# Output stage of a hybrid retention and state space layer: first weights loaded and scaled in the stage before, last products placed between the last pass's blocks

## The chip, the cores and the metric

The kernel runs on the 8 cores of one Trainium2 chip. Each core computes one batch element; nothing is exchanged between cores. The metric is device time in microseconds of the slowest core. Three runs of the kernel before took 2416.24, 2463.01 and 2537.84 us, median 2463.01.

## The reference, cut to what matters

A latent stream of 2048 tokens by 1024 features passes a retention branch and a state space branch, each ending in 2048 features per token. The part that the change touches is the merge and the end:

```python
o_ret = (yr * jax.nn.silu(g_ret)) @ p['w_ret_o']        # yr normed, times ret_gn_w
o_ssd = (ys * p['ssd_norm_w']) @ p['w_ssd_o']
g_r, g_s = jnp.split(gates, 2, axis=-1)                 # gates: 2048 columns of h @ w_in
out = (jax.nn.sigmoid(g_r) * o_ret + jax.nn.sigmoid(g_s) * o_ssd) @ p['w_out']
x_new = x + gate_l * rmsnorm(out, p['norm_post'])
```

## The kernel before

Five stages follow each other; `join` (line 125) makes every engine wait for the others between them. Each engine has an order of instructions of its own, written out by hand, and waits on semaphores; waiting, it holds up all that stands behind in its order.

**State space stage (`stage_s`, line 936).** Eight groups of 256 features. For group G, 16 steps c follow a backward scan of 17 steps; in steps c the next group is projected and convolved (tiles `raw`, `acc`), so in group 7, the last, `raw`, `acc` and the projection weights `wz` lie free. PE computes decay exponents, scores and outputs, ACT exponentiates and evacuates, DVE masks, scales and gates, POOL weights the inputs of the forward state (`fwd_x`). SP loads the rows of exponents four steps at a time (`quad`, line 1037; two quads ahead) and stores the results (`y_store`, line 1048) to `ysT_scr`; at the end it waits until stores 62 and 63 have landed (line 1070).

**Output stage (`stage_o`, line 1570).** Eight passes n: 0 to 3 are the 256-column quarters of the retention branch, 4 to 7 those of the state space branch. A pass has four token blocks tb of 512 tokens, each with two halves f of 128 features: unit u = 8n + 2tb + f, 64 in all. A unit is 8 matmuls of the gate (line 1638, step `og`), a sigmoid on ACT (1684, `sg`), 16 matmuls of the branch (1646, `oo`) and a product on DVE (1708 or 1712, `om`). Passes 4 to 7 add the product to `mT` on POOL (1745, `madd`). PE's unit u waits for `om` of u-2.

The branch weights reach `wo[n % 2]` through two staging tiles: SP loads `wst` in pieces of 256 KB (`w_stage`, 1597), ACT scales each by the norm's weight into `wo` (`weights`, 1662, two ACTIVATEs a piece, `wcast`). The pieces of pass n+1 stand in ACT's order behind the sigmoids of block 0 (pieces 0 to 3) and block 1 (4 to 7) of pass n; those of pass 0 stand ahead of everything. The inputs `yB` come in four loads of 2 MB (`y_load`, 1590). SP's order is: y load 0, the eight pieces of pass 0, y loads 1 to 3, `Gt`, then the pieces of pass 1. POOL loads the gate weights `wg` (`gate_weights`, 1730), those of passes 0 and 1 first.

**Last products.** After all units come 16 tiles t of 128 tokens: 16 matmuls (1657, `of_mm`), two squares with row sums on ACT (1696, `fsq`), their sum on DVE (1719, `fsum`), a root on ACT (1698, `frt`), its reciprocal on DVE (1723, `frc`), a scaling on DVE from PSUM (1727, `scl`), the addition of x on POOL (1753, `res`) and a store by SP (1624). Tile t may overwrite its banks once `scl` of t-2 is done. SP loads the x tiles into `yB` (1621).

## Time and profile before

| | value |
|---|---|
| median of three runs | 2463.01 us |
| the profiled execution | 2436.96 us |
| its span, core 7, the slowest | 2435.9 us |
| spans of the other cores | 2398.9 to 2427.0 us |
| PE busy | 1977.2 us (81%) |
| DVE, ACT, POOL busy | 1396.6, 1070.8, 618.1 us |
| mean granted TensorE clock, core 7 | 0.888 |

The times are of one execution and of its slowest core. All times in the rows count from the start of the span. The output stage fills the last 461 us of it. PE's busy time in a stretch says how much of it was matmuls; the releaser behind a row says which instruction ended the idle time ahead of it; a granted clock of 1.00 is 2.4 GHz, 0.50 is 1.2 GHz.

### The profile page before, as it was taken

Reading aid. Unit: us, or ns where it says so; the run is one execution under the profiler, and the core shown is the slowest. Engines: PE = TensorE matmul, PEld = TensorE weight load, DVE = VectorE, ACT = ScalarE, POOL = GpSimd, SP = SyncE. Lnnn points to the kernel's source line nnn. Section 1 sums busy time; section 2 is a strip of 40 time slices with the busy share of each in tenths; the row PEclk is TensorE's granted clock in tenths of the full one; section 3 lists DMA queues with packets and bytes.
Section 4 is the critical chain, followed back from the end, with each engine's and each line's share of the span. In section 5 each row is a group of like instructions: output and inputs, shape, how many; then the busy total and the mean of one; then the engine's idle time right before and its main releaser. Section 6 shows DMA issues by size and latency. Waiting matters only on the chain.

```text
span 2435.9 us, 37514 instructions; the slowest of 8 cores (2398.9 to 2435.9 us)
## 1 busy us (share of the span) xinstructions
PE 1977.2 (81%) x11496; PEld 993.9 (41%) x11496; DVE 1396.6 (57%) x1891; ACT 1070.8 (44%) x1886; POOL 618.1 (25%) x616
## 2 busy tenths in 40 slices
PE   7827998989988567978878786868788638999996
PEld 7813444444434333434434343434344313444442
DVE  0163555445446447888989797989889731111125
ACT  0122535434344244665656465656656532323223
POOL 0001233333333213232232323232322200002225
PEclk9858999998889878988989797979889668999999
DMA  5372203113010221101111111111010045464142
GB/s 149 115 158 67 31 18 57 22 29 51 18 31 16 46 49 18 20 18 24 23 24 22 22 24 24 18 24 22 18 24 15 11 104 160 108 152 113 43 162 114
DMA packets 161920, 131.84 MB, mean 54 GB/s; under 512 B 40210, under 2 KB 152850, under 8 KB 161299
## 3 DMA queue, kind: packets, MB, share of 16 engines
q1 hardware_dynamic: 93090, 97.86, 12.9%
q0 software_dynamic: 68640, 31.59, 11.2%
q8 instruction: 101, 1.65, 0.3%
q14 instruction: 89, 0.73, 0.1%
HBM read 134.27 MB, written 26.74 MB: 66 GB/s over the span
## 4 chain that ended last, share of the span: by engine, by line
PE 59%; DVE 14%; issue 11%; ACT 7%; DMA 3%; POOL 2%; SPq 1%; DVEq 1%; ACTq 0%; POOLq 0%
PE ps_all L1087 9%; PE ps_all L1646 8%; PE ps_all L379 7%; PE ps_all L368 5%; PE ps_all L1638 4%; PE ps_all L1111 3%; PE ps_all L195 3%; PE ps_all L1109 3%; DVE s_acc L1381 2%; PE ps_all L1096 2%; PE ps_all L401 2%; DVE s_Ms L1391 2%; DMA s_wst<-w_ret_o 1%; DVE s_hT L254 1%; DVE s_Tb L1435 1%
## 5 line engine op out<-in xcount | busy, mean ns | idle before, releaser
L1381 DVE SCALAR_TENSOR_TENSOR s_acc<-s_raw,s_vecs,s_acc 128x2308 f32<-128x2308 f32 (+1 forms) x128 | 331.8, 2593 | 5.7 <-DVE s_acc L1378 0.5
L1087 PE MATMUL ps_all<-s_hT,s_wxS 128*128 128x512 bf16 (+1 forms) x1216 | 288.2, 391 | 35.8 <-POOLq L129 17.0
L379 PE MATMUL ps_all<-s_wR,s_hT 128*128 128x512 bf16 x1088 | 266.5, 400 | 8.9 <-ACT s_Gs L543 8.7
L1522 POOL TENSOR_TENSOR s_xwf<-s_XB,s_wall 128x256 bf16<-128x256 bf16 x136 | 156.5, 1151 | 452.9 <-PE ps_all L1192 452.7
L1646 PE MATMUL ps_all<-s_yB,s_wo 128*128 128x512 bf16 x1024 | 233.4, 381 | 22.6 <-ACT s_wo L1671 22.6
L1087 PEld LDWEIGHTS ps_all<-s_hT,s_wxS 128*128 128x128 bf16 x1216 | 122.2, 105 | 165.7 <-issue 64.7
L1257 ACT ACTIVATE s_Dec<-ps_all 128x512 f32<-128x512 f32 x256 | 147.2, 596 | 79.6 <-PE ps_all L1111 74.9
L379 PEld LDWEIGHTS ps_all<-s_wR,s_hT 128*128 128x128 bf16 x1088 | 108.8, 102 | 140.4 <-issue 57.8
L1522 POOL TENSOR_TENSOR s_xwb<-s_XB,s_wall 128x256 bf16<-128x256 bf16 x136 | 104.9, 782 | 227.7 <-ACT s_XB L1312 147.5
L1646 PEld LDWEIGHTS ps_all<-s_yB,s_wo 128*128 128x128 bf16 x1024 | 100.7, 98 | 145.9 <-issue 26.7
L1391 DVE TENSOR_TENSOR s_Ms<-ps_all,s_Dec 128x1024 bf16<-128x1024 f32 x128 | 155.6, 1215 | 0.3 <-issue 0.3
L1270 ACT ACTIVATE s_raw<-ps_all 128x512 f32<-128x512 f32 (+1 forms) x152 | 85.2, 561 | 126.4 <-PE ps_all L1087 126.3
L1638 PE MATMUL ps_all<-s_hT,s_wg 128*128 128x512 bf16 x512 | 124.3, 387 | 19.8 <-DMA s_wg<-w_in 11.2
L589 ACT ACTIVATE s_yn<-ps_all,s_nmr,s_rstd 128x512 f32<-128x512 f32 x64 | 46.3, 773 | 200.8 <-DVE s_nmr L711 200.8
L1708 DVE TENSOR_TENSOR s_mT<-ps_all,s_sg 128x512 bf16<-128x512 f32 x32 | 22.0, 691 | 190.6 <-PE ps_all L1646 160.4
L368 PE MATMUL ps_all<-s_hT,s_wR 128*128 128x512 bf16 x512 | 126.2, 398 | 4.5 <-ACT s_KT L534 4.5
L1096 PE MATMUL ps_all<-s_hT,s_wzS 128*128 128x512 bf16 x512 | 126.4, 396 | 3.2 <-issue 1.3
L1684 ACT ACTIVATE s_sg<-ps_all 128x512 f32<-128x512 f32 x64 | 37.6, 591 | 192.6 <-PE ps_all L1638 192.6
L677 DVE COPY s_yT<-ps_all 128x512 bf16<-128x512 bf16 x64 | 27.2, 425 | 159.7 <-PE ps_all L467 159.7
L1400 DVE TENSOR_TENSOR s_gi<-ps_all,s_ecs 128x512 bf16<-128x512 f32 x128 | 87.5, 683 | 38.8 <-PE ps_all L1134 38.5
L1109 PE MATMUL ps_all<-s_negm,s_identb 128*128 128x512 bf16 x256 | 104.5, 408 | 0.9 <-ACT s_Dec L1257 0.8
L1111 PE MATMUL ps_all<-s_ER,s_EL 15*128 15x512 bf16 x256 | 105.1, 410 | 0.0
(210 smaller groups left out, 3806.8 us busy)
## 6 DMA issues: line engine op xcount, KB each, us to landing
s_wst<-w_mod SPq DMA_DIRECT2D x12, 1024.0 KB, 6.2
...
s_wR<-w_in POOLq DMA_DIRECT2D x8, 1024.0 KB, 13.6
yrT_scr<-s_yT SPq DMA_DIRECT2D x32, 256.0 KB, 2.3
s_wxS<-w_in POOLq DMA_DIRECT2D x32, 256.0 KB, 4.4
...
s_yB<-yrT_scr SPq DMA_DIRECT2D x4, 2048.0 KB, 15.9
s_wst<-w_ret_o SPq DMA_DIRECT2D x32, 256.0 KB, 2.9
```

Of the source, the lines that this page charges most:

```text
L368: ins = pe.matmul(ps, lhsT=wR["kq".index(kind)][:, kc, t * 128:(t + 1) * 128], rhs=hT[:, kc, 256 + b * 512:768 + b * 512], start=(kc == 0) ...
L379: ins = pe.matmul(ps, lhsT=hT[:, kc, tt * 128:(tt + 1) * 128], rhs=wR[2 if kind == "v" else 3][:, kc, :], start=(kc == 0), stop=(kc == 7))
L1087: ins = pe.matmul(ps[:, 0:w], lhsT=wx[k % 2][:, kc, :], rhs=hT[:, kc, t0:t0 + w], start=(kc == 0), stop=(kc == 7))
L1096: ins = pe.matmul(ps, lhsT=wz[:, kc, fc * 128:(fc + 1) * 128], rhs=hT[:, kc, 256 + blk * 512:768 + blk * 512], start=(kc == 0), stop=(kc = ...
L1109: pe.matmul(bank(d), lhsT=identb[:], rhs=negm[:, d, :], start=True, stop=False)
L1111: pe.matmul(bank(d).rearrange("p (r i) -> p r i", r=4), lhsT=EL[32 * d:32 * d + 15, m % 2, o:o + 128], rhs=ER[32 * d:32 * d + 15, m % 2, : ...
L1257: act.activation(out=Dec[c % 2][:, d, :], in_=bank(d), func=AF.Exp).then_inc(*ct.step("Dec", g, c, d))
L1381: dve.scalar_tensor_tensor(out=acc[:, u:2308], in0=raw[k % 2][:, u + kk:2308 + kk], scalar=wk, in1=acc[:, u:2308], op0=ALU.mult, op1=ALU.a ...
L1391: dve.tensor_tensor(out=Ms[c % 2][:].rearrange("p d r i -> p (d r) i"), in0=bank(4)[:, 0:128].unsqueeze(1).broadcast_to([128, 8, 128]), in ...
L1522: return pool.tensor_tensor(out=out[:].rearrange("p (r q) -> p r q", q=64), in0=XB[g % 2][:, t, 0:256].rearrange("p (r q) -> p r q", q=64) ...
L1638: ins = pe.matmul(bank(2 + u % 2), lhsT=wg[n % 2][:, kc, f * 128:(f + 1) * 128], rhs=hT[:, kc, 256 + tb * 512:256 + (tb + 1) * 512], start ...
L1646: ins = pe.matmul(bank(u % 2), lhsT=wo[n % 2][:, kc, f * 128:(f + 1) * 128], rhs=yB[:, tb, kc, :], start=(kc == 0), stop=(kc == 15))
```

## The change

In group 7 of the state space stage SP loads the branch weights of pass 0 in four pieces of 512 KB into `raw`, ahead of quad 30; ACT scales them into `wo0`, which lies in `acc`, four ACTIVATEs each after steps 6, 8, 10 and 12 (`first_weights`); POOL loads the gate weights of pass 0 into `wz` after its last `fwd_x`. `raw`, `acc` and `wz` therefore live on through the output stage. There, SP issues the four y loads first and the pieces of pass 1 behind them; `Gt` is loaded only when all weights are scaled, since the staging tiles now lie in it. ACT and POOL first wait for stores 62 and 63. The 16 last tiles are cut up: tiles 0 to 3 stand behind block 1 of pass 7, 4 to 7 behind block 2, 8 to 15 behind block 3. ACT's root and DVE's reciprocal are replaced by two POOL instructions (`last_root`: a TENSOR_SCALAR, and a TENSOR_TENSOR with pow and -0.5); POOL adds x for tile t-1 behind the root of tile t; ACT's squares of tile t wait for `fsum` of t-2. The output tiles `oF` lie in `raw`. The x loads of block tb+1 stand ahead of the stores of block tb. The rest of the diff, not shown, is semaphore names and the moved allocations. The core of it:

```diff
@@ -1059,6 +1057,11 @@
...
+            if g == 7 and c == 2:
+                sp.wait_ge(*ct.at("conv", 7, 3))
+                for q in range(4):
+                    sp.dma_start(out=raw[q // 2][:, q % 2 * 1024:q % 2 * 1024 + 1024].rearrange("p (a b) -> p a b", b=256),
+                                 in_=w_ret_o_d.rearrange("(kc p) n -> p kc n", p=128)[:, q * 4:q * 4 + 4, 0:256]).then_inc(*ct.slot("wod", q, q))
...
@@ -1325,6 +1328,15 @@
...
+        def first_weights(q):
+
+            act.wait_ge(*ct.landed("wod", q))
+            for j in range(4):
+                kc = q * 4 + j
+                ins = act.activation(out=wo0[:, kc, :], in_=raw[q // 2][:, q % 2 * 1024 + j * 256:q % 2 * 1024 + (j + 1) * 256], func=AF.Identity,
+                                     scale=vecs[:, V_GNW + kc:V_GNW + kc + 1])
+            ins.then_inc(*ct.step("wcast", 4 + q))
...
@@ -1348,6 +1360,8 @@
...
                     square(G, c // 2)
+                if G == 7 and c in (6, 8, 10, 12):
+                    first_weights((c - 6) // 2)
...
@@ -1552,6 +1566,8 @@
...
             if G == 7:
+                pool.wait_ge(*ct.at("sproj", ("z", 7, 3, 1)))
+                pool.dma_start(out=wz[:], in_=w_in_v[:, :, 12352:12608]).then_inc(*ct.slot("wgl", 0, 0))
                 break
...
@@ -1570,18 +1586,20 @@
...
-    wo = [sb("wo%d" % i, [128, 16, 256], BF16, ph) for i in range(2)]
-    wg = [sb("wg%d" % i, [128, 8, 256], BF16, ph) for i in range(2)]
+    wo = [wo0, sb("wo1", [128, 16, 256], BF16, ph)]
+    wg = [wz, sb("wg1", [128, 8, 256], BF16, ph)]
...
-    wst = [sb("wst%d" % i, [128, 2, 256], F32, ph) for i in range(2)]
+
+    Gt = sb("Gt", [128, 1024], F32, ph)
+    wst = [Gt[:, i * 512:(i + 1) * 512].rearrange("p (a b) -> p a b", b=256) for i in range(2)]
...
     xF = [yB[:, tb, :, :].rearrange("p a b -> p (a b)").bitcast(F32)[:, i * 1024:(i + 1) * 1024] for tb in range(4) for i in range(4)]
-    oF = [sb("oF%d" % i, [128, 1024], F32, ph) for i in range(4)]
+    oF = [raw[i // 2][:, i % 2 * 1024:i % 2 * 1024 + 1024] for i in range(4)]
...
-    Gt = sb("Gt", [128, 1024], F32, ph)
-    ssf = sb("ssf", [128, 4], F32, ph)
+    ssf = [sb("ssf%d" % i, [128, 4], F32, ph) for i in range(2)]
+    nhalf = sb("nhalf", [128, 1], F32, ph)
...
@@ -1595,18 +1613,13 @@
...
-            if i >= 2:
+            if i >= 10:
                 sp.wait_ge(*ct.at("wcast", i - 2))
...
-        y_load(0, 0)
-        for q in range(8):
-            w_stage(0, q)
-        for tb in range(1, 4):
+        for tb in range(4):
             y_load(0, tb)
-        sp.wait_ge(*ct.at("gtst", 0))
-        sp.dma_start(out=Gt[:], in_=gt_d[0:1, :].partition_broadcast(128)).then_inc(*ct.dma("gtl", 0))
...
@@ -1615,17 +1628,39 @@
...
+        def x_load(tb):
+            sp.wait_ge(*ct.at("oo", unit(7, tb, 1)))
+            for t in range(tb * 4, tb * 4 + 4):
+                sp.dma_start(out=xF[t], in_=x_d[t * 128:(t + 1) * 128, :]).then_inc(*ct.slot("xf", t // 4, t))
+
+        sp.wait_ge(*ct.at("gtst", 0))
+        sp.wait_ge(*ct.at("wcast", 63))
+        sp.dma_start(out=Gt[:], in_=gt_d[0:1, :].partition_broadcast(128)).then_inc(*ct.dma("gtl", 0))
+        x_load(0)
+        for tb in range(4):
+            if tb < 3:
+                x_load(tb + 1)
+            for t in range(tb * 4, tb * 4 + 4):
+                sp.wait_ge(*ct.at("res", t))
+                sp.dma_start(out=out_d[t * 128:(t + 1) * 128, :], in_=oF[t % 4][:]).then_inc(*ct.slot("of", t % 4, t))
...
     def on_pe():
+        def last_tile(t):
+            po = bank(4 + 2 * (t % 2), 2)
+            if t == 0:
+                pe.wait_ge(*ct.landed("wfl", 0))
+            if t % 4 == 0:
+                pe.wait_ge(*ct.at("madd", unit(7, t // 4, 1)))
+            if t >= 2:
+                pe.wait_ge(*ct.at("scl", t - 2))
+            for half in range(2):
+                for kc in range(8):
...
+            ins.then_inc(*ct.step("of_mm", t))
...
@@ -1645,18 +1680,11 @@
...
-        pe.wait_ge(*ct.landed("wfl", 0))
-        for t in range(16):
...
+                if n == 7 and tb > 0:
+                    for t in range(tb * 4 - 4, tb * 4):
+                        last_tile(t)
+        for t in range(12, 16):
+            last_tile(t)
...
@@ -1672,8 +1700,18 @@
...
-        for q in range(8):
-            weights(0, q)
+        def last_squares(t):
+            po = bank(4 + 2 * (t % 2), 2)
+            act.wait_ge(*ct.at("of_mm", t))
+            if t >= 2:
+                act.wait_ge(*ct.at("fsum", t - 2))
...
+        for n in (62, 63):
+            act.wait_ge(*ct.landed("ysd", n))
...
@@ -1685,19 +1723,24 @@
...
-        for t in range(16):
+                if n == 7 and tb > 0:
+                    for t in range(tb * 4 - 4, tb * 4):
+                        last_squares(t)
+        for t in range(12, 16):
+            last_squares(t)
+
+    def on_dve():
+        def last_norm(t):
             po = bank(4 + 2 * (t % 2), 2)
...
-                act.wait_ge(*ct.at("frc", t - 1))
...
-            act.wait_ge(*ct.at("fsum", t))
...
-    def on_dve():
+            if t == 0:
+                dve.wait_ge(*ct.at("gtl", 0))
+            dve.wait_ge(*ct.at("fsq", t, 1))
+            dve.tensor_tensor(out=ssf[t % 2][:, 2:3], in0=ssf[t % 2][:, 0:1], in1=ssf[t % 2][:, 1:2], op=ALU.add).then_inc(*ct.step("fsum", t))
+            dve.wait_ge(*ct.at("frc", t))
+            if t >= 4:
+                dve.wait_ge(*ct.landed("of", t - 4))
+            dve.scalar_tensor_tensor(out=oF[t % 4][:], in0=po, scalar=ssf[t % 2][:, 3:4], in1=Gt[:], op0=ALU.mult, op1=ALU.mult).then_inc(*ct.step("scl", t))
+
...
@@ -1710,21 +1753,11 @@
...
-        dve.wait_ge(*ct.at("gtl", 0))
-        for t in range(16):
...
-            if t > 0:
-                dve.wait_ge(*ct.at("frt", t - 1))
-            dve.tensor_tensor(out=ssf[:, 2:3], in0=ssf[:, 0:1], in1=ssf[:, 1:2], op=ALU.add).then_inc(*ct.step("fsum", t))
...
-            if t > 0:
-                dve.wait_ge(*ct.at("scl", t - 1))
-            dve.reciprocal(out=ssf[:, 3:4], in_=ssf[:, 3:4]).then_inc(*ct.step("frc", t))
...
+                if n == 7 and tb > 0:
+                    for t in range(tb * 4 - 4, tb * 4):
+                        last_norm(t)
+        for t in range(12, 16):
+            last_norm(t)
...
@@ -1733,8 +1766,22 @@
...
-        for n in range(2):
-            gate_weights(n)
+        def last_root(t):
+            pool.wait_ge(*ct.at("fsum", t))
+            pool.tensor_scalar(out=ssf[t % 2][:, 3:4], in0=ssf[t % 2][:, 2:3], scalar1=1.0 / 1024.0, scalar2=EPS, op0=ALU.mult, op1=ALU.add).then_inc(*ct.step("frt", t))
+            pool.wait_ge(*ct.at("frt", t))
+            pool.tensor_tensor(out=ssf[t % 2][:, 3:4], in0=ssf[t % 2][:, 3:4], in1=nhalf[:], op=ALU.pow).then_inc(*ct.step("frc", t))
+
+        def last_sum(t):
+
+            pool.wait_ge(*ct.landed("xf", t // 4 * 4 + 3))
+            pool.wait_ge(*ct.at("scl", t))
+            pool.tensor_tensor(out=oF[t % 4][:], in0=oF[t % 4][:], in1=xF[t], op=ALU.add).then_inc(*ct.step("res", t))
+
+        pool.memset(nhalf[:], -0.5)
+        for n in (62, 63):
+            pool.wait_ge(*ct.landed("ysd", n))
+        gate_weights(1)
         for n in range(8):
...
@@ -1743,14 +1790,19 @@
...
+                    if n == 7 and tb > 0:
+                        for t in range(tb * 4 - 4, tb * 4):
+                            last_root(t)
+                            if t > 0:
+                                last_sum(t - 1)
...
+        for t in range(12, 16):
+            last_root(t)
+            last_sum(t - 1)
+        last_sum(15)
...
@@ -1765,9 +1817,13 @@
...
+
+        raw = [sb("raw%d" % i, [128, 2312], F32) for i in range(2)]
+        acc = sb("acc", [128, 2308], F32)
+        wz = sb("wzS", [128, 8, 256], BF16)
+        wo0 = acc[:].bitcast(BF16)[:, 0:4096].rearrange("p (a b) -> p a b", b=256)
...
-        wz = sb("wzS", [128, 8, 256], BF16, mid)
...
```

## Rows read from the trace of the kernel before

**Rows 1.** Windows of core 7: length, busy us of each engine, PEclk, DMA share, GB/s.

```profile
1915.00:1974.00 59.00, 49.88 (x452) 25.24 (x452) 48.31 (x73) 31.65 (x67) 7.59 (x11) 0.85 0.07 19
1974.00:2010.50 36.50, 3.57 (x8) 1.05 (x8) 0.69 (x1) 7.62 (x18) 1.82 (x2) 0.50 0.68 162
2010.50:2031.00 20.50, 20.43 (x88) 8.86 (x88) 1.38 (x2) 2.31 (x3) 0.00 (x0) 0.93 1.02 330
...
2039.40:2352.90 313.50, 313.23 (x1440) 141.43 (x1441) 41.29 (x60) 79.11 (x164) 42.03 (x38) 0.99 0.41 107
2352.90:2435.90 83.00, 57.67 (x257) 23.92 (x255) 46.69 (x49) 26.55 (x81) 38.67 (x17) 0.96 0.32 127
```

**Rows 2.** Timeline of PE, output stage's start: start, length, instructions, idle before.

```profile
2010.57 4.98 PE L1646 MATMUL ps_all<-s_yB,s_wo 128*128 128x512 bf16 x16 [22.59 <-ACT s_wo L1671]
...
2039.44 3.57 PE L1638 MATMUL ps_all<-s_hT,s_wg 128*128 128x512 bf16 x8 [8.35 <-DVE s_mT L1708]
```

**Rows 3.** Chain of waits, same stretch: start, length, what.

```profile
1978.12 16.12 DMA s_wst<-w_ret_o
...
2023.27 8.84 DMA s_wst<-w_ret_o
```

**Rows 4.** Timeline of ACT: pass 1's first weights, and the sigmoids behind them.

```profile
2032.20 1.70 ACT L1671 ACTIVATE s_wo<-s_wst,s_vecs 128x256 bf16<-128x256 f32 x4 [14.23 <-DMA s_wst<-w_ret_o]
...
2037.93 1.06 ACT L1684 ACTIVATE s_sg<-ps_all 128x512 f32<-128x512 f32 x2
```

**Rows 5.** Timeline of SP's DMA issues: the rows of quad 30, and y loads 1 to 3.

```profile
1922.94 0.27 SPq L1044 DMA_DIRECT2D s_ER<-xa_scr  x1
...
2006.77 10.32 SPq L1593 DMA_DIRECT2D s_yB<-yrT_scr  x3
```

**Rows 6.** DMA issues on the page: size of one, median us to landing.

```profile
s_wst<-w_ret_o SPq DMA_DIRECT2D x32, 256.0 KB, 2.9
```

**Rows 7.** Tile s_yB in 1975 to 2030 us: its four loads, issue to landing.

```profile
DMA to landing us min/median/max: 9.8/15.9/20.4
```

**Rows 8.** Groups of instructions: count, busy us, mean ns, idle before.

```profile
L1671 ACT ACTIVATE s_wo<-s_wst,s_vecs 128x256 bf16<-128x256 f32 x128 | 56.6, 499 | 90.2 <-DMA s_wst<-w_ret_o 63.8 <-DMA s_wst<-w_ssd_o 26.2
```

**Rows 9.** Timeline of ACT in group 7: an odd step's first exponentials.

```profile
1957.71 1.24 ACT L1257 ACTIVATE s_Dec<-ps_all 128x512 f32<-128x512 f32 x2 [1.46 <-PE ps_all L1111]
```

**Rows 10.** Timeline of PE in the last products: tiles 0 and 1, tile 2, tile 15.

```profile
2352.91 7.07 PE L1657 MATMUL ps_all<-s_wf,s_mT 128*128 128x512 bf16 x32
...
2361.73 3.61 PE L1657 MATMUL ps_all<-s_wf,s_mT 128*128 128x512 bf16 x16 [1.75 <-DVE s_oF L1727]
...
2421.41 3.61 PE L1657 MATMUL ps_all<-s_wf,s_mT 128*128 128x512 bf16 x16 [0.98 <-DVE s_oF L1727]
```

**Rows 11.** Timeline of DVE and POOL: tile 0's sum and scaling, tile 15's sum, two additions.

```profile
2358.19 0.16 DVE L1719 TENSOR_TENSOR s_ssf<-s_ssf 128x1 f32<-128x1 f32 x1 [4.18 <-ACT s_junkF L1696]
...
2360.30 1.28 DVE L1727 SCALAR_TENSOR_TENSOR s_oF<-ps_all,s_ssf,s_Gt 128x1024 f32<-128x1024 f32 x1
...
2426.00 2.34 POOL L1753 TENSOR_TENSOR s_oF<-s_oF,s_yB 128x1024 f32<-128x1024 f32 x1 [2.25 <-DVE s_oF L1727]
...
2426.87 1.48 DVE L1719 TENSOR_TENSOR s_ssf<-s_ssf 128x1 f32<-128x1 f32 x1 [1.01 <-ACT s_junkF L1696]
...
2430.59 2.34 POOL L1753 TENSOR_TENSOR s_oF<-s_oF,s_yB 128x1024 f32<-128x1024 f32 x1 [2.25 <-DVE s_oF L1727]
```

**Rows 12.** Timeline of the retention stage: a root taken by POOL with pow.

```profile
823.86 0.18 DVE L704 BATCH_NORM_AGGREGATE s_mv<-s_st 128x2 f32<-128x6 f32 x1
...
824.63 0.71 POOL L755 TENSOR_TENSOR s_rstd<-s_rstd,s_mhalf 128x2 f32<-128x2 f32 x1
...
825.59 0.16 DVE L711 SCALAR_TENSOR_TENSOR s_nmr<-s_mv,s_rstd 128x2 f32<-128x2 f32 x1 [1.54 <-POOL s_rstd L755]
```

**Rows 13.** Timeline of group 7: POOL and DVE at the same time.

```profile
1930.28 0.61 POOL L1522 TENSOR_TENSOR s_xwf<-s_XB,s_wall 128x256 bf16<-128x256 bf16 x1 [4.25 <-PE ps_all L1192]
...
1930.58 1.22 DVE L1391 TENSOR_TENSOR s_Ms<-ps_all,s_Dec 128x1024 bf16<-128x1024 f32 x1
```

45 lines of the change are left out of this document (7 added, 38 removed).

## The prediction, written before the change was run

> **What bounds the kernel now.** The windows come first: they cut the end of core 7's span into stretches [rows 1]. Through passes 0 to 7, from 2039.4 to 2352.9 us, PE is busy 313.2 of 313.5 us at a granted clock of 0.99; nothing in that stretch can be won. Idle PE lies in three places beside it. From 1974 to 2010.5 us PE does 3.57 us of work in 36.5 us. From 2031 to 2039.4 us it stands still for 8.35 us [rows 2]. In the last products it is busy 57.7 of 83.0 us. That is 66.5 us off PE, and the change aims at all three. In group 7 of the stage before, DVE is busy 48.3 of 59 us and ACT 31.7 [rows 1].
>
> PE's timeline names the releasers: the first branch product starts at 2010.57 us, released by ACT's scaling of weights, and unit 4's gate at 2039.44 us, released by a product on DVE [rows 2]. The chain of waits says what lies under both: the first weight piece of pass 0 takes 16.12 us to land, behind y load 0 and two gate weight loads, and the first piece of pass 1 lands at 2032.11 us (2023.27 + 8.84), behind y loads 1 to 3 and `Gt` [rows 3]. So the second stall is a chain: piece lands, ACT scales four pieces, the sigmoid of unit 2 stands behind them in ACT's order (2037.93 us) [rows 4], DVE multiplies, PE may start unit 4.
>
> **The change, part by part: the start.** Weights 0 are ready before the stage, so the first branch product waits for y load 0 alone, and the stall at unit 4 waits for y loads 0 to 3 and a piece of pass 1. The pace of the queue: from the issue at 2006.77 us [rows 5] to 2032.11 us went 7.08 MB (three y loads of 2.10 MB, `Gt` 0.52, a piece 0.26) in 25.3 us; about 2 us of that is latency, as a piece of 0.26 MB lands in 2.9 us in the median [rows 6]. That makes 3.3 us per MB, 6.9 us per y load. The window beside it shows 330 GB/s and a DMA share of 1.02, so the engines were full [rows 1]. The first piece of pass 0 took 16.5 us from y load 0's issue (about 1977.7 us) for 2.36 MB, where that pace gives 9.8: the two gate weight loads cost 6.7 us [rows 3]. One of them goes into group 7, so 3.4 stay.
>
> - y load 0 lands at 1977.7 + 2.0 + 6.9 + 3.4 = 1990.0 us. Units 0 to 3 need the 20.4 us that they took before (2010.57 to 2031.0, slow clock at first) [rows 1, 2] and end at 2010.5.
> - The first piece of pass 1 lands after 2.0 + (8.39 + 0.26) x 3.3 + 3.4 = 34.0 us, at 2011.7. The sigmoid follows 5.8 us later (2037.93 less 2032.11) [rows 3, 4], PE 1.5 us after that [rows 2]: unit 4 at 2019.0 instead of 2039.44. PE again stands still for some 8 us there; this stall stays and only comes earlier.
>
> The gain is **20.4 us**. Its bounds: 23.8 if the remaining gate load takes nothing from the y loads; 10.9 if a y load costs the 9.8 us of the quickest landing [rows 7] and not 6.9. I take the pace, since three loads in a row showed it.
>
> Moved instructions at the start: PE's gate of unit 0 no longer waits for a load, but its end (about 1979) is ahead of y load 0 either way. ACT and POOL wait for stores 62 and 63, which land at about 1977.1; behind ACT's wait is only a sigmoid that needs PE's gate, behind POOL's the gate weights of pass 1, needed 40 us later. The eight pieces leave SP's queue, `Gt` goes behind the last scaling in pass 6, over 60 us ahead of its use. The switch to y loads of the second branch in pass 4 keeps its order and its 0.2 us.
>
> **Group 7.** SP issues four loads of 512 KB after `y_store(6, 7)`, at about 1911 us; 2.1 MB at 3.3 us per MB are through by 1920, ahead of quad 30's issue at 1922.94 [rows 5], which is what they could delay; the queue is at 19 GB/s there [rows 1]. ACT gets 16 ACTIVATEs of 0.50 us [rows 8], back to back 1.70 us for four [rows 4], after even steps. ACT sits idle 1.46 us there, until PE's exponents [rows 9]; what overruns by some 0.3 us delays a `Dec` that DVE wants a step later. ACT goes to about 95% in these steps, so not all is hidden: I charge **0.5 us**. Bounds: 0, and 4 x 1.70 = 6.8 if none is. POOL's gate load stands behind its last `fwd_x`, nothing waits behind it, and it has 30 us to land.
>
> **The last products.** PE needs 3.455 us a tile (two in 7.07 us, of which 0.16 is the drain of the last) [rows 10], so the 16 cost 55.3 us wherever they stand. What changes is how often tile t waits for `scl` of t-2. The new chain from a tile's start: DVE's sum 5.46 us later (2426.87 less 2421.41) [rows 10, 11]; from a DVE statistic through POOL's two instructions to DVE's next 1.73 us (823.86 to 825.59), taken from the retention stage, which does the same with 2 columns [rows 12]; scaling to PE's start 1.43 us (2360.30 to 2361.73) [rows 10, 11]. Together 8.62 us, where two tiles take 6.91: a stall of 1.71 us. In a batch of four tiles behind a block only the third waits for it: one stall each for tiles 0 to 3 and 4 to 7, three for 8 to 15, 8.6 us. On top comes the lock in [rows 11]: DVE's sum, 0.16 us when alone, took 1.48 us and ended at 2428.35, with POOL's addition (2428.34). POOL's addition of t-1 now starts after its root, 7.05 us from the start of t, and lasts to 9.4; the sum of t+1 is due at 8.92, so 0.5 us are lost once in each of the three batches, 1.5 us. Tile 15 starts 51.8 + 8.6 + 1.5 = 61.9 us of PE's time after tile 0; before it was 68.5 (2352.91 to 2421.41). The end behind it: root by 6.94, addition of tile 14 to 9.4, of tile 15 to 11.8, store and end another 3.0 us as before (2432.93 to 2435.9) [rows 11], 14.8 with the waits against 14.5. The gain is **6.3 us**. Bounds: 16.7 without any stall, and the first rival below.
>
> Covered and costed at nothing: the loads of x for a block are issued a block ahead, or behind the stores of the block before, at least 8 us before POOL adds them, where the quickest 2 MB took 9.8 us [rows 7], and a block of x is four loads of 512 KB; units between batches, as `om` of the units ahead of a batch is done before it; `madd` for a tile, a block old. If that cover went, POOL's `last_sum` would hold `last_root` of the next tile but one.
>
> **Sum.** 2436.96 - 20.4 + 0.5 - 6.3 = 2410.8 us, **2411**, 1.1% under the profiled execution of before. That execution is 26 us below the median shown (2463.01) and 21 above the lowest (2416.24). A measurement of this kernel can tell some 2% from no change.
>
> **The rivals.**
>
> *POOL's addition holds the scaling too.* Scaling t and addition t-1 now start together. If DVE's scaling is held like its sum, each tile runs in series: root 1.48, addition 2.45, scaling 1.43, next sum 0.1, or 5.46 us. From tile 8 to the end that is 10.8 + 7 x 5.46 + 5.4 = 54.4 us against 44.6; the two batches before lose 1.9 and 3.8 more. Time 2411 + 15.5 = **2426**. For it: the sum was held, and the scaling has a pointer and `Gt` in SBUF. Against it: DVE's masking, one input in PSUM and one in SBUF, took its usual 1.22 us beside a POOL instruction that took its usual 0.61 [rows 13]. Chance 0.15. The Trainium skill, SBUF — State Buffer, Who interferes with whom, says that a DVE instruction with two SBUF inputs contends with a GpSimd instruction that reads SBUF, and one with at most one does not; by that rule the scaling runs free and the forecast stands. Both rows here [rows 11, 13] agree with it; none here shows a scaling with a pointer beside POOL.
>
> *The y loads come slowly (slower than before).* All eight cores now ask for 8.4 MB at once. If each load took the median landing of 15.9 us [rows 7], the last would land at 2041.3 and unit 4 start at 2049.5, 10.1 us later than before: **2441**. It decides from 14.9 us a load on, where the start loses the 6 us that the tail gains. For it: y load 0 took about that beside two gate loads. Against it: 330 GB/s [rows 1] with three of these loads in flight. Chance 0.07.
>
> *More than forecast.* The y loads run undisturbed (23.8) and the tail has no stall (16.7): **2397**. It needs POOL's root in next to nothing. Chance 0.1 for the region near it.
>
> **How the numbers follow.** Forecast 0.68, its own range 2397 to 2428 by the bounds (10.9 and 6.3 won, 6.8 lost gives 2427). The range must also hold executions that differ as those before do, 21 us down and 26 up: 2384 to 2445. Faster by over 2% would need 49 us, which no case gives against the same execution; only the scatter, or the high median, gives it: 0.25. Slower by over 2% has the slow y loads and the scatter: 0.04. Within 2%: 0.71.
>
> **What would show it.** Right: PE's first branch product near 1990, released by y load 0; a stall of 6 to 10 us ahead of unit 4; group 7 as long as before; stalls of 1.7 us ahead of tiles 2, 6, 10, 12, 14; scalings of 1.28 us beside additions. Wrong: scalings of over 3 us; `s_Ms` released by `s_Dec` in steps 6 to 13; the first stall ended by anything but y.

## The result, and the profile after

The changed kernel took 2389.45 us in the median of nine executions (2385.68 to 2609.84), against 2419.26 us (2415.44 to 2537.84, ten executions) for the kernel before on the same chip. The ratio is 0.9867, with a 95% interval of 0.9849 to 0.9885: about 32 us less, and within the 2% called no change. The medians here count every execution; every ratio leaves out those in which one die stood back behind the other at a lower clock. The profiled execution of the changed kernel took 2386.31 us, with a span of 2385.3 us.

The two profiled spans differ by 50.6 us, and that is more than the change did. The profile of before (2436.96 us) is some 18 us above the median of before measured now, and 20.5 us of the difference lie ahead of the last square sums on PE in group 7 (at 1972.59 and 1952.06 us), nearly all of it in code that is the same in both. So the comparison starts from that point, which both kernels have. From there to the end, the eight cores of before took 459 to 463 us and those of after 430 to 434.

The windows of core 6, cut much as rows 1 were; the second begins at the last square sums, where that of [rows 1] begins 1.4 us behind them (length, busy us of PE, PEld, DVE, ACT and POOL, PEclk, DMA share, GB/s):

```profile
1893.00:1952.00 59.00, 46.19 (x454) 24.18 (x454) 52.09 (x83) 38.99 (x87) 8.95 (x13) 0.90 0.25 64
1952.00:1971.10 19.10, 3.95 (x11) 1.18 (x11) 0.69 (x1) 2.77 (x4) 0.97 (x2) 0.60 0.77 177
1971.10:1992.70 21.60, 21.60 (x88) 9.14 (x88) 1.39 (x2) 0.79 (x2) 0.00 (x0) 0.88 0.94 294
1992.70:1999.90 7.20, 0.07 (x1) 0.00 (x0) 0.76 (x2) 4.34 (x11) 0.00 (x0) 0.78 0.37 111
1999.90:2291.70 291.80, 291.72 (x1344) 131.94 (x1345) 38.57 (x56) 76.44 (x160) 37.42 (x34) 0.99 0.40 102
2291.70:2385.30 93.60, 77.53 (x354) 33.55 (x351) 26.77 (x37) 24.39 (x68) 54.76 (x53) 0.97 0.44 157
```

The reader sees three things beside [rows 1]. The stretch ahead of the first branch product, in which PE is nearly idle, is 19.1 us long, where it was 36.5 (38.0 from the last square sums). The second stall is still there, 7.2 us with ACT busy for 4.34 of them. The last window is longer than before, since it now holds four units of pass 7, and PE is busy 77.5 of 93.6 us in it instead of 57.7 of 83.0.

PE's timeline, start of the output stage (gate of unit 0, branch of unit 0, gate of unit 4):

```profile
1954.95 3.57 PE L1673 MATMUL ps_all<-s_hT,s_wzS 128*128 128x512 bf16 x8 [2.51 <-DVEq L129]
1971.10 6.13 PE L1681 MATMUL ps_all<-s_yB,s_acc 128*128 128x512 bf16 x16 [12.58 <-DMA s_yB<-yrT_scr]
...
1999.98 3.57 PE L1673 MATMUL ps_all<-s_hT,s_wzS 128*128 128x512 bf16 x8 [7.21 <-DVE s_mT L1751]
```

The first branch product waits for y load 0 itself; in [rows 2] it waited for ACT's scaling. Unit 4 waits for the same product on DVE as in [rows 2]. From the last square sums to the first branch product went 19.04 us (before 37.98), and to unit 4 47.92 us (before 66.85): the start gave 18.9 us.

ACT's timeline shows what lies under the second stall, as [rows 4] did before:

```profile
1992.51 1.70 ACT L1699 ACTIVATE s_wo<-s_Gt,s_vecs 128x256 bf16<-128x256 f32 x4 [12.86 <-DMA s_Gt<-w_ret_o]
1996.19 0.91 ACT L1699 ACTIVATE s_wo<-s_Gt,s_vecs 128x256 bf16<-128x256 f32 x2 [1.98 <-DMA s_Gt<-w_ret_o]
1997.65 0.91 ACT L1699 ACTIVATE s_wo<-s_Gt,s_vecs 128x256 bf16<-128x256 f32 x2 [0.55 <-DMA s_Gt<-w_ret_o]
1998.46 1.06 ACT L1722 ACTIVATE s_sg<-ps_all 128x512 f32<-128x512 f32 x2
```

The sigmoids of units 2 and 3 start at 1998.46, behind four pieces of pass 1's weights. ACT waited 12.86 us for the first of them, although the sigmoid of unit 2 had its gate since 1984. The first piece came 35.9 us after y load 0's issue at 1956.62:

```profile
1956.62 23.05 SPq L1611 DMA_DIRECT2D s_yB<-yrT_scr  x4
1979.71 19.28 SPq L1619 DMA_DIRECT2D s_Gt<-w_ret_o  x6
```

PE's timeline of the last products, all sixteen tiles, two to a row:

```profile
2291.79 7.07 PE L1660 MATMUL ps_all<-s_wf,s_mT 128*128 128x512 bf16 x32
2299.85 7.09 PE L1660 MATMUL ps_all<-s_wf,s_mT 128*128 128x512 bf16 x32 [0.99 <-DVE s_raw L1742]
...
2317.14 7.07 PE L1660 MATMUL ps_all<-s_wf,s_mT 128*128 128x512 bf16 x32
2325.34 7.07 PE L1660 MATMUL ps_all<-s_wf,s_mT 128*128 128x512 bf16 x32 [1.13 <-DVE s_raw L1742]
...
2342.61 7.07 PE L1660 MATMUL ps_all<-s_wf,s_mT 128*128 128x512 bf16 x32
2351.10 7.28 PE L1660 MATMUL ps_all<-s_wf,s_mT 128*128 128x512 bf16 x32 [1.43 <-DVE s_raw L1742]
2359.30 7.28 PE L1660 MATMUL ps_all<-s_wf,s_mT 128*128 128x512 bf16 x32 [0.92 <-DVE s_raw L1742]
2367.50 7.28 PE L1660 MATMUL ps_all<-s_wf,s_mT 128*128 128x512 bf16 x32 [0.92 <-DVE s_raw L1742]
```

Each pair of tiles needs 6.91 us of PE. The distances between starts inside a batch (8.06, 8.20, 8.49, 8.20, 8.20) give the stalls ahead of tiles 2, 6, 10, 12 and 14: 1.15, 1.29, 1.58, 1.29 and 1.29 us, 6.6 in all. From tile 0 to the end are 93.51 us, of which four units of pass 7 take 4 x 5.18 = 20.7; that leaves 72.8 against 83.0 before. The last products gave 10.2 us. DVE and POOL, tiles 9 and 10 (the sum of tile 9, the sum and the scaling of tile 10; POOL's additions for tiles 8 and 9):

```profile
2351.45 0.38 DVE L1738 TENSOR_TENSOR s_ssf<-s_ssf 128x1 f32<-128x1 f32 x1 [0.50 <-ACT s_junkF L1711]
...
2356.49 0.16 DVE L1738 TENSOR_TENSOR s_ssf<-s_ssf 128x1 f32<-128x1 f32 x1 [1.87 <-ACT s_junkF L1711]
2357.87 1.28 DVE L1742 SCALAR_TENSOR_TENSOR s_raw<-ps_all,s_ssf,s_Gt 128x1024 f32<-128x1024 f32 x1 [1.22 <-POOL s_ssf L1773]
```

```profile
2349.47 2.35 POOL L1779 TENSOR_TENSOR s_raw<-s_raw,s_yB 128x1024 f32<-128x1024 f32 x1
...
2356.81 0.19 POOL L1771 TENSOR_SCALAR s_ssf<-s_ssf 128x1 f32<-128x1 f32 x1 [1.32 <-DVE s_ssf L1738]
2357.15 0.55 POOL L1773 TENSOR_TENSOR s_ssf<-s_ssf,s_nhalf 128x1 f32<-128x1 f32 x1
2357.67 2.35 POOL L1779 TENSOR_TENSOR s_raw<-s_raw,s_yB 128x1024 f32<-128x1024 f32 x1
```

The scaling at 2357.87 runs wholly beside POOL's addition (2357.67 to 2360.02) and takes the 1.28 us that it took alone in [rows 11]. The sum at 2351.45, with both inputs in SBUF, ends with the addition that began at 2349.47 and takes 0.38 instead of 0.16: the lock of [rows 11] is there, small and in one tile.

In the kernel before, that lock was more than a detail: POOL's addition held DVE's sum in 15 of the 16 tiles (1.20 to 2.10 us instead of 0.16), and it set the pace. Two scalings there, of tiles 14 and 15:

```profile
2424.57 1.28 DVE L1727 SCALAR_TENSOR_TENSOR s_oF<-ps_all,s_ssf,s_Gt 128x1024 f32<-128x1024 f32 x1 [0.17 <-DVE s_ssf L1723]
...
2429.16 1.28 DVE L1727 SCALAR_TENSOR_TENSOR s_oF<-ps_all,s_ssf,s_Gt 128x1024 f32<-128x1024 f32 x1 [0.17 <-DVE s_ssf L1723]
```

The 4.59 us between them are the scaling (1.28), POOL's start (0.15), its addition (2.34), at whose end DVE's sum ends too [rows 11], and root and reciprocal (0.81). PE needs 3.455 us a tile. In the changed kernel the addition stands behind the next root, and two tiles take 8.20 us instead of 9.18.

### The profile page after: what moved, and what is told of

It is laid out like the page before. It is cut to its first block, busy times and chain, and to the rows that moved or that the text cites. A ratio compares the mean times of both kernels' runs of the same rounds, so it can differ in the third digit from the quotient of the medians.

```text
span 2385.3 us, 37474 instructions; the slowest of 8 cores (2358.4 to 2385.3 us)
## 1 busy us (share of the span) xinstructions
PE 1955.7 (82%) x11496; PEld 990.7 (42%) x11496; DVE 1374.7 (58%) x1875; ACT 1063.2 (45%) x1869; POOL 630.0 (26%) x649
## 4 chain that ended last, share of the span: by engine, by line
PE 60%; DVE 13%; issue 12%; ACT 8%; POOL 3%; DMA 2%; SPq 1%; DVEq 1%; ACTq 0%; POOLq 0%
PE ps_all L1090 10%; PE ps_all L1681 9%; PE ps_all L379 6%; PE ps_all L368 4%; PE ps_all L1673 4%; PE ps_all L195 3%; PE ps_all L1114 3%; PE ps_all L1112 3%; PE ps_all L1099 2%; DVE s_Ms L1405 2%; PE ps_all L1660 2%; DVE s_acc L1395 2%; DVE s_Tb L1449 1%; DVE s_hT L254 1%; PE ps_all L401 1%
## 5 line engine op out<-in xcount | busy, mean ns | idle before, releaser
L379 PE MATMUL ps_all<-s_wR,s_hT 128*128 128x512 bf16 x1088 | 256.5, 387 | 12.1 <-ACT s_Gs L543 11.8
L1681 PE MATMUL ps_all<-s_yB,s_acc 128*128 128x512 bf16 x512 | 118.3, 385 | 12.6 <-DMA s_yB<-yrT_scr 12.6
L1681 PE MATMUL ps_all<-s_yB,s_wo 128*128 128x512 bf16 x512 | 115.7, 379 | 0.0
L1755 DVE TENSOR_TENSOR s_tm<-ps_all,s_sg 128x512 f32<-128x512 f32 x32 | 22.1, 692 | 136.8 <-PE ps_all L1681 122.8
## 6 DMA issues: line engine op xcount, KB each, us to landing
s_wR<-w_in POOLq DMA_DIRECT2D x8, 1024.0 KB, 10.1
s_yB<-yrT_scr SPq DMA_DIRECT2D x4, 2048.0 KB, 21.6
```

What stands on the lines that cost most here:

```text
L379: ins = pe.matmul(ps, lhsT=hT[:, kc, tt * 128:(tt + 1) * 128], rhs=wR[2 if kind == "v" else 3][:, kc, :], start=(kc == 0), stop=(kc == 7))
L1681: ins = pe.matmul(bank(u % 2), lhsT=wo[n % 2][:, kc, f * 128:(f + 1) * 128], rhs=yB[:, tb, kc, :], start=(kc == 0), stop=(kc == 15))
```

## Experiments

Twelve runs were made in three sets; two of them repeat a kernel. Each set has its own executions of the kernel before (median 2417.92, 2423.99 and 2420.51 us), and each ratio is to them. An edit is to the changed kernel unless said otherwise.

### The halves by themselves

**start_only**: the start and group 7 as changed; the last products behind pass 7, with the root on ACT and DVE, as before. The same goes for ACT, DVE, POOL and SP.

```
-                        if n == 7 and tb > 0:
-                            for t in range(tb * 4 - 4, tb * 4):
-                                last_tile(t)
-                for t in range(12, 16):
-                    last_tile(t)
+                pe.wait_ge(*ct.landed("wfl", 0))
+                for t in range(16):
+                    po = bank(4 + 2 * (t % 2), 2)
...
```

> The changed kernel with the last products put back as they were before (16 tiles behind all units, root on ACT, reciprocal on DVE, x loads ahead of all stores). Theory, two gains that add: the start alone is worth what the two traces show between the last square sums of group 7 and unit 4's gate, 66.9 us before and 47.9 after, so 19 us, 0.8% under the kernel before, with its last products as long as before (82 to 84 us from tile 0's start to the end). Rival, one gain sits elsewhere (group 7 shortened, or the allocation): then this run gains 24 us or more, or under 14.

Measured: ratio 0.9911 [0.9881, 0.9941], 21.5 us less than before (14 to 29 by the interval); the profiled execution took 2400.06 us.

**tail_only**: the kernel before, with the new last products: order, root on POOL and x loads a block ahead.

```
+                        if n == 7 and tb > 0:
+                            for t in range(tb * 4 - 4, tb * 4):
+                                last_tile(t)
...
+                    pool.tensor_tensor(out=ssf[t % 2][:, 3:4], in0=ssf[t % 2][:, 3:4], in1=nhalf[:], op=ALU.pow).then_inc(*ct.step("frc", t))
```

> The kernel before with nothing but the new last products (tiles between the blocks of pass 7, root and power on POOL, x loads between stores). Theory, two gains that add: unit 4 to the end took 396.5 us before and 385.3 after, so 11 us, 0.45% under the kernel before. Rival, the tail gains only with the start (because the order of SP's queue or Gt's late load matters): under 6 us here.

Measured: ratio 0.9962 [0.9942, 0.9982], 2414.4 us, 9.2 us less than before (4 to 14 by the interval).

**change_again**: the changed kernel, for this set's comparison.

> The changed kernel itself, beside its two halves on the same chip. Theory: the halves add to it, 30 us, a ratio near 0.987. Rival: it gains 4 us or more beyond the sum of the halves.

Measured: ratio 0.9885 [0.9859, 0.9911], 2395.32 us, 27.8 us less. The halves sum to 30.7, inside its interval (0.9859 and 0.9911 of 2417.92 are 34.1 and 21.5 us less). They add up within what the ratios can tell: neither gives back what the other wins, and their sizes agree with those that the two traces show (18.9 and 10.2). The profiles say the same more sharply. From the last square sums to the end, the median core of start_only took 17.5 us less than that of before, of tail_only 9.6 and of the change 29.0, where the halves sum to 27.1.

### Is group 7 free?

**cast_twice**: in group 7, each batch of four weight ACTIVATEs is followed by four more of the same form into a buffer that is free by then.

```
-                    for j in range(4):
+                    for j in (0, 1, 2, 3, 4, 5, 6, 7):
+                        if j > 3:
+                            act.activation(out=XB[0][:].rearrange("p a b -> p (a b)")[:, (q * 4 + j - 4) * 256:(q * 4 + j - 3) * 256], in_=raw[q // 2][:, q % 2 * 1024 + (j - 4) * 256:q % 2 * 1024 + (j - 3) * 256], func=AF.Identity, scale=vecs[:, V_GNW:V_GNW + 1])
+                            continue
```

> The changed kernel, and each of the 16 ACTIVATEs on the first weights is followed by a second one of the same size into a tile that is free in group 7 (32 instead of 16, 6.8 us more of ACT in steps 6 to 12). Theory, the first 16 lie in ACT's idle time and use nearly all of it: the last group gets 3 to 7 us longer and so does the kernel, since idle time of 1.5 us a step is gone. Rival, ACT is not near the bound of group 7 at all (DVE is): the doubled load costs under 1 us.

Measured: ratio 0.9901 [0.9879, 0.9923], 2396.18 us, against 0.9885 for the change in the same set. The stretch from the row load of quad 31 to the last square sums took 34.6 to 37.4 us on the cores. It took 28.04 in the kernel before and 27.65 in the change, within 0.03 us on every core. ACT on core 3 of this kernel, a double batch and the exponentials behind it:

```profile
1933.59 1.69 ACT L1339 ACTIVATE s_acc<-s_raw,s_vecs 128x256 bf16<-128x256 f32 x4
1935.18 1.69 ACT L1336 ACTIVATE s_XB<-s_raw,s_vecs 128x256 bf16<-128x256 f32 x4
1936.78 0.58 ACT L1260 ACTIVATE s_Dec<-ps_all 128x512 f32<-128x512 f32 x1
```

The doubled work is 6.8 us and the stretch grew by 7 to 10, somewhat more than expected. The two ratios differ by only 4 us, which their intervals do not tell from nothing; the reading rests on the stretch, which is long on all eight cores. So the first 16 ACTIVATEs cost nothing because they fill idle time of ACT in these steps, and there is no room for a second set, which goes fully onto the path. Why it costs more than its own length was not settled.

### The stall ahead of unit 4

The traces of before and after suggest that what holds PE is not the y loads but ACT's order: the sigmoids of block 1 are queued behind four pieces that land last. Three kernels separate this from a slow y load 0 and from the gate load.

**pieces_late**: in pass 0, ACT takes the pieces a block later.

```
-if n < 7 and tb < 2:
-    for q in range(4 * tb, 4 * tb + 4):
+k = tb - 1 if n == 0 else tb
+if n < 7 and 0 <= k < 2:
+    for q in range(4 * k, 4 * k + 4):
         weights(n + 1, q)
```

> The changed kernel, and ACT scales the pieces of pass 1 one block later (behind the sigmoids of blocks 1 and 2 of pass 0, not 0 and 1). Theory, the stall of 5 to 9 us ahead of unit 4 is the sigmoid of unit 2 standing behind pieces that have not landed: the stall goes, PE's clock does not fall for it (1.8 us more), units run on, 7 to 10 us less than the changed kernel, about 2379 us where that has 2387. Rival, it is the y loads: PE then waits for y load 2 at the same place, and nothing is gained. Second rival: the pieces of pass 1 are late and PE stalls ahead of the first branch product of pass 1 instead.

Measured: ratio 0.9829 [0.9799, 0.9858], 2382.70 us. PE's only waits of over 0.15 us between the first branch product and the last products, on its slowest core:

```profile
2075.28 1.89 PE L1673 MATMUL ps_all<-s_hT,s_wzS 128*128 128x512 bf16 x8 [1.95 <-DVE s_mT L1752]
...
2162.93 3.57 PE L1673 MATMUL ps_all<-s_hT,s_wzS 128*128 128x512 bf16 x8 [4.62 <-DVE s_tm L1756]
```

The stall ahead of unit 4 is gone on all eight cores, and ACT shows why:

```profile
1987.14 0.60 ACT L1722 ACTIVATE s_sg<-ps_all 128x512 f32<-128x512 f32 x1 [4.58 <-PE ps_all L1673]
1990.82 1.70 ACT L1699 ACTIVATE s_wo<-s_Gt,s_vecs 128x256 bf16<-128x256 f32 x4 [3.08 <-DMA s_Gt<-w_ret_o]
```

The sigmoids run when PE's gates are done, that of unit 3 at 1987.14 among them, and the first piece, which came 37.9 us after y load 0's issue (1952.92), holds none of them. From the last square sums to the end the median core took 424.6 us instead of some 432.7 (the median of two profiles of the change): 8 us, about the size of the stall (4.6 to 9.3 us). The cores differ more than that, 421 to 435 us; the slowest one, shown here, took 434.7, with waits of 1.95 us in pass 2 and 4.62 in pass 4. These waits need not be a part of the win handed on: a core of change_again has them too (1.93 and 3.32 us), and in both the first piece came after 37.9 us.

**gate_late**: POOL loads pass 1's gate weights only after y load 0 has landed.

```
 pool.wait_ge(*ct.landed("ysd", n))
+pool.wait_ge(*ct.landed("yb", 0, 0))
 gate_weights(1)
```

> The changed kernel, and POOL loads the gate weights of pass 1 only once y load 0 has landed. Theory, that load takes engine time from y load 0 (3.4 us by the pace of the queue): the first branch product starts 2 to 4 us earlier after y load 0's issue, but unit 4 still waits for the pieces behind all y loads, so the kernel's time moves by under 1 us. Rival: the two do not share anything that counts, and the first branch product starts 10.6 to 17 us after the issue as in the changed kernel.

Measured: ratio 0.988 [0.985, 0.991], 2394.21 us. On its slowest core:

```profile
1972.95 5.00 PE L1681 MATMUL ps_all<-s_yB,s_acc 128*128 128x512 bf16 x16 [7.91 <-DMA s_yB<-yrT_scr]
...
2005.72 1.86 PE L1673 MATMUL ps_all<-s_hT,s_wzS 128*128 128x512 bf16 x4 [12.23 <-DVE s_mT L1751]
```

The first branch product starts 8.2 to 10.4 us after the issue of y load 0 instead of 10.6 to 17.2: the gate load had taken up to some 5 us from it. But the stall ahead of unit 4 grew from 4.6 to 9.3 us to 10.4 to 12.2. The first piece came 35.4 us after the issue, as before, and the total did not move (median core 434.4 us, against 432.7). The price of the gate load that I charged to the y load is real, and it is not on the path that sets the end. What it costs the first piece is not tested: on this core the gate load, issued at 1973.4 us, landed after 14.6 us, still ahead of that piece (1998.5).

**y0_parts**: y load 0 in four loads of 0.5 MB, and PE waits for each.

```
-                for tb in range(4):
+                for q in range(4):
+                    sp.dma_start(out=yB[:, 0, q * 4:(q + 1) * 4, :], in_=yrT_d[:, 0:512].rearrange("(kc p) t -> p kc t", p=128)[:, q * 4:(q + 1) * 4, :]).then_inc(*ct.slot("wod", q, "y", q))
+                for tb in range(1, 4):
...
+                                if u == 0 and kc % 4 == 0:
+                                    pe.wait_ge(*ct.landed("wod", "y", kc // 4))
```

> The changed kernel, and y load 0 comes in four loads of 512 KB, each with its own semaphore, for which the first branch product waits one after the other. Theory, PE's first branch matmul starts 4 to 7 us after the issue of y load 0, not 11 to 17, but unit 4 still waits for the pieces of pass 1: under 1 us gained. Rival, the stall ahead of unit 4 shrinks with the earlier start: 3 us or more.

Measured: ratio 0.9886 [0.9846, 0.9926], 2390.46 us. The first branch product starts 3.7 to 5.2 us after the issue, and nothing is won: on the slowest core PE then waits for the later parts and for unit 4:

```profile
1962.85 1.02 PE L1685 MATMUL ps_all<-s_yB,s_acc 128*128 128x512 bf16 x4 [2.37 <-DMA s_yB<-yrT_scr]
...
1971.22 1.87 PE L1685 MATMUL ps_all<-s_yB,s_acc 128*128 128x512 bf16 x4 [4.39 <-DMA s_yB<-yrT_scr]
...
2000.87 3.57 PE L1675 MATMUL ps_all<-s_hT,s_wzS 128*128 128x512 bf16 x8 [7.59 <-DVE s_mT L1755]
```

The first piece came after 35.2 us here too, and after 31.5 to 35.7 us on the eight cores, against 32.4 to 36.5 in the change. Its landing hardly depends on how the bytes ahead of it are cut; that it follows their number was not tested. As long as unit 4 hangs on it, an earlier start of PE only lengthens the stall.

### The last products

**two_by_two**: tiles 0 to 11 stand two behind each unit of blocks 1 to 3, on all four engines, instead of four behind each block (the new lines are one level deeper, in the loop over f).

```
-if n == 7 and tb > 0:
-    for t in range(tb * 4 - 4, tb * 4):
-        last_tile(t)
+    if n == 7 and tb > 0:
+        for t in range(tb * 4 - 4 + 2 * f, tb * 4 - 2 + 2 * f):
+            last_tile(t)
```

> The changed kernel, and its last tiles 0 to 11 stand two behind each unit of pass 7 from block 1 on, not four behind each block. Theory, only the third tile of a batch waits for a scaling: five stalls (1.15, 1.29, 1.58, 1.29, 1.29 us, 6.6 together) become two ahead of tiles 12 and 14, 3.5 to 4 us less than the changed kernel. Rival, something else becomes late (POOL's madd ahead of the roots, DVE's product behind the scalings): a wait of 1 us or more ahead of units 61 to 63, and under 2 us gained.

Measured: ratio 0.9859 [0.9823, 0.9894], 2392.12 us.

```profile
2343.51 7.07 PE L1660 MATMUL ps_all<-s_wf,s_mT 128*128 128x512 bf16 x32
2355.60 7.07 PE L1660 MATMUL ps_all<-s_wf,s_mT 128*128 128x512 bf16 x32
2363.80 7.07 PE L1660 MATMUL ps_all<-s_wf,s_mT 128*128 128x512 bf16 x32 [1.13 <-DVE s_raw L1742]
2372.00 7.07 PE L1660 MATMUL ps_all<-s_wf,s_mT 128*128 128x512 bf16 x32 [1.13 <-DVE s_raw L1742]
```

Stalls are left ahead of tiles 12 and 14 alone, where no unit stands between. From tile 0 to the end are 94.4 us with five units in it, one more than in the change; without that unit 89.25, against 93.5: 4.2 us less, which answers to the three stalls removed (1.15 + 1.29 + 1.58 = 4.0). In the ratio this is too small to tell from the change. From the last square sums to the end the median core took 429.4 us, 3.3 less than in the change.

**act_root**: the root goes back to ACT (square root) and DVE (reciprocal), as in the kernel before; the order of the tiles stays.

```
+act.activation(out=ssf[t % 2][:, 3:4], in_=ssf[t % 2][:, 2:3], func=AF.Sqrt, scale=1.0 / 1024.0, bias=EPS)
+dve.reciprocal(out=ssf[t % 2][:, 3:4], in_=ssf[t % 2][:, 3:4])
-pool.tensor_scalar(out=ssf[t % 2][:, 3:4], in0=ssf[t % 2][:, 2:3], scalar1=1.0 / 1024.0, scalar2=EPS, op0=ALU.mult, op1=ALU.add)
-pool.tensor_tensor(out=ssf[t % 2][:, 3:4], in0=ssf[t % 2][:, 3:4], in1=nhalf[:], op=ALU.pow)
```

> The changed kernel, and the root of each last tile is taken by ACT again (Sqrt on ACT, reciprocal on DVE), with tiles and additions where the change put them. Theory, POOL's two instructions were needed because of the place, not of their speed: from DVE's sum to the scaling they take 1.38 us, ACT and DVE took 2.11 us for tile 0 with its table load and 0.8 us less without it, but now a sigmoid stands between the batches, so a table of 1.28 us is loaded twice for each of them: the chain without a load is some 0.5 us shorter, so stalls in tiles 8 to 15 shrink from 1.3 to about 0.8 us, and the first tiles of the batches get the load. All in all within 2 us of the changed kernel. Rival, the root on ACT stands ahead of the next tile's squares and each batch gets slower: 3 us or more.

Measured: ratio 0.9912 [0.988, 0.9943], 2399.02 us. From tile 0 to the end went 96.9 us on six cores, 3.4 more than in the change (100.8 and 104.0 on the other two; the latter had a granted clock of 0.83 there, the slowest core 0.97). My theory had said under 2; the size that its rival named held. On the slowest core, ACT in tile 4, and DVE in tiles 4, 7 and 12:

```profile
2332.73 1.28 ACT L1713 ACT_TABLE_LOAD   x1 [0.34 <-DVE s_ssf L1740]
```

```profile
2332.49 0.16 DVE L1740 TENSOR_TENSOR s_ssf<-s_ssf 128x1 f32<-128x1 f32 x1 [4.29 <-ACT s_junkF L1711]
...
2334.66 1.28 DVE L1746 SCALAR_TENSOR_TENSOR s_raw<-ps_all,s_ssf,s_Gt 128x1024 f32<-128x1024 f32 x1 [0.17 <-DVE s_ssf L1742]
...
2344.94 1.89 DVE L1740 TENSOR_TENSOR s_ssf<-s_ssf 128x1 f32<-128x1 f32 x1 [0.61 <-ACT s_junkF L1711]
...
2375.46 1.50 DVE L1740 TENSOR_TENSOR s_ssf<-s_ssf 128x1 f32<-128x1 f32 x1 [1.01 <-ACT s_junkF L1711]
...
2377.69 1.28 DVE L1746 SCALAR_TENSOR_TENSOR s_raw<-ps_all,s_ssf,s_Gt 128x1024 f32<-128x1024 f32 x1 [0.17 <-DVE s_ssf L1742]
```

Two things are lost. First, a sigmoid now stands ahead of each batch, so ACT loads a table, 1.28 us, ahead of the batch's first root. From the start of the sum to the start of the scaling, tile 4 takes 2.17 us (2332.49 to 2334.66), where with POOL's root the first tiles of the batches take 1.35 to 1.38, and the scaling of a batch's first tile is what its third tile waits for. Second, POOL, free of the root, adds right behind each scaling, and the sum of a later tile falls into that: seven of the 16 sums were held, for 1.16 to 1.89 us. Without a table load and without the hold, the root is quicker here: 0.73 us from the end of the sum to the scaling in tile 12 (2376.96 to 2377.69), where POOL's root takes 1.22.

The stalls ahead of tiles, from the distances of their starts on PE, give the shares. Ahead of tiles 2, 6 and 10, where the table load counts, they are 1.91, 2.08 and 2.08 us instead of 1.15, 1.29 and 1.58: 2.0 us more. In the last four tiles, where no table is loaded and the sums of tiles 11 to 15 are held, they are 4.05 us together instead of 2.58: 1.5 us more. So of the 3.4 us the table loads are some 2.0 and the early additions some 1.5.

### Together

**all_three**: pieces_late, gate_late and two_by_two in one.

> The three edits together (pieces one block later, gate weights of pass 1 behind y load 0, last tiles two behind each unit). Theory, they add, and the gate load's 2 to 4 us now count, since nothing behind absorbs them: 13 to 17 us less than the changed kernel, a ratio to the kernel before of 0.981. Rival, the pieces of pass 1 are the next thing late: under 10 us.

> The three edits together once more, beside the further version. Theory: 0.979 to 0.981 of the kernel before. Rival: the first result was 5 us lucky, 0.983.

Measured: 0.9788 [0.9753, 0.9822], 2375.16 us, and in the next set 0.9818 [0.9793, 0.9844], 2374.12 us. That is about 2% under the kernel before; both intervals reach to either side of 2%, so whether it is faster by more than that stays unclear. From the last square sums to the end, the median core took 416.1 and 417.1 us instead of 432.7, 16 us less. The three edits were worth 8, nothing and 4.2 alone, 12. That the other 4 us are the earlier y load, which may count once the pieces are late, would fit, but no run shows it, and 4 us between cores is near what can be told.

**best**: all_three with y load 0 in four parts, and the pieces late in pass 4 too (`k = tb - 1 if n % 4 == 0 else tb`).

> The three edits together, y load 0 in four parts, and the pieces of pass 5 one block later as well. Theory: with unit 4 no longer waiting for pieces the earlier start counts, 3 to 4 us, and PE's wait of 0.6 to 3.6 us in pass 4 goes, another 1 to 2 us: 4 to 6 us less than all_three, a ratio to the kernel before of 0.976 or 0.977. Rival, PE now runs ahead of y loads 1 to 3 and waits for each: under 2 us gained.

Measured: 0.9825 [0.9799, 0.9852], 2375.29 us, no better than all_three. My theory had it 4 to 6 us faster; the rival's size, under 2, held, but not its reason: PE's longest wait for a y load was 1.1 us. PE on its slowest core, the gates of units 5 and 6:

```profile
1994.47 1.89 PE L1675 MATMUL ps_all<-s_hT,s_wzS 128*128 128x512 bf16 x8
...
2003.77 3.52 PE L1675 MATMUL ps_all<-s_hT,s_wzS 128*128 128x512 bf16 x8 [3.96 <-DVE s_mT L1756]
```

and ACT at the same time:

```profile
1996.49 1.70 ACT L1703 ACTIVATE s_wo<-s_Gt,s_vecs 128x256 bf16<-128x256 f32 x4 [9.75 <-DMA s_Gt<-w_ret_o]
2000.39 1.96 ACT L1703 ACTIVATE s_wo<-s_Gt,s_vecs 128x256 bf16<-128x256 f32 x4 [2.19 <-DMA s_Gt<-w_ret_o]
2002.26 1.06 ACT L1726 ACTIVATE s_sg<-ps_all 128x512 f32<-128x512 f32 x2
```

It is the old stall, one block later (all_three had it too, with 0 to 4.3 us ahead of unit 6): PE is 5 us further on, the first piece still lands 33.7 us after the issue, and now the sigmoid of unit 4 stands behind it. The stall of pass 4 is gone, and PE gave the same back in pass 0 (3.6 to 5.6 us on the cores). Taking the pieces two blocks late, which would follow from this, was not tried.

## Why the prediction was right, and where its steps were off

**The sum.** Forecast 2411 us, measured 2389.45; the range of 2384 to 2445 holds it, and it is within 2% of before, which had 0.71. But the forecast was 2411 because it started from an execution of 2436.96 us, and the narrower range that came from its own bounds, 2397 to 2428, does not hold 2389.45. It is the width added for scatter that does, and to that extent the absolute number was luck. Its difference was 26.2 us, the measured one 30 from the same point in both traces and 32 by the ratio. Of the 21.6 us between forecast and median, some 18 are the distance of the profiled execution from the median measured now, and the other 4 are in my terms.

**The start, 20.4 us forecast, 18.9 measured.** The step held as written: y load 0 releases the first branch product, and PE waits for unit 4 again, 7.2 us where I had written some 8. The size was off by 1.5. The first branch product came 14.5 us after y load 0's issue and not 12.3, the first piece after 35.8 and not 34.0, so unit 4 came after 43.4 instead of 41.3; half a microsecond came back because y load 0 was issued earlier after the last square sums. The 3.3 us per MB of three loads in a row was slightly too quick for four loads and a gate load at once: the four landed in 14.3 to 26.5 us from their issues, where [rows 7] have 9.8 to 20.4.

What I did not see is that the time of the first branch product, with the 3.4 us that the gate load adds to it, does not act on the end at all while unit 4 waits for the piece. gate_late and y0_parts moved the first branch product earlier by some 4 and 10 us, and the end by nothing. The same 3.4 us in the sum for the piece are not tested by any run. I had named the chain (piece, four scalings, sigmoid, product, PE) and treated its bound as traffic; pieces_late shows that it is an order on ACT, and that some 8 us of it could be had by changing that order.

**Group 7, 0.5 us forecast, nothing measured** (28.04 and 27.65 us, 0.4 less than before, on every core). cast_twice shows that it was a near thing: the same amount once more costs at least its full length.

**The last products, 6.3 us forecast, 10.2 measured.** The stalls stand where they were forecast, ahead of tiles 2, 6, 10, 12 and 14, and tail_only gives 9.2 us by itself. Two terms were mis-sized. The chain that I put at 8.62 us is 8.20: from DVE's sum to its scaling 1.38 us (2356.49 to 2357.87) and not the 1.73 of [rows 12], of which 0.16 is the pow (0.55 us for one column, 0.71 for two) and the rest shorter steps around it, and the sum comes 5.39 us after the tile's start instead of 5.46. That is 0.42 in each of five stalls, 2.1. And the lock on DVE's sum, charged at 1.5, was met once, for 0.22 us: with a shorter root POOL's addition is over before most sums. The row of that lock was read as a detail of one tile; it had set the pace of the last products before (4.59 us a tile). As their length was taken from the trace, 68.5 us, the sum did not suffer from it. Stalls of 6.6 us in place of 10.1 are 3.5 of the 3.9 us; the other 0.4 are the end behind tile 15 (14.4, forecast 14.8).

**The passes** gave 0.9 us more, which I had costed at nothing: the wait of 0.23 us in pass 4 is gone, and the rest is below what two executions can tell.

**The rivals.** *POOL's addition holds the scaling* is out: the scaling took 1.28 us in all 16 tiles, in 15 of them beside an addition of 2.35, while the sum was held in one tile, in act_root in seven, for up to 1.89 us, and in the kernel before in 15. The Trainium skill, SBUF — State Buffer, Who interferes with whom, says that a DVE instruction with two SBUF inputs contends with a GpSimd one that reads SBUF, and that one with at most one SBUF input does not, outside the 2-port perf modes. This case's traces agree in both halves: the sum with two SBUF inputs was held (1.89 us), the scaling with one in PSUM was not (1.28), although it also reads a scalar through a pointer in SBUF. *The y loads come slowly*: the longest landing was 26.5 us, but those are overlapping loads, and unit 4 came early all the same; out. *More than forecast* (2397) has the right sign and the wrong reason: the tail has its stalls, and the y load did not run undisturbed.
